# Two-block transformer on one core: bank claims per tile, an earlier closing sum, modulations two tiles on, and another order of the decay work on VectorE

**Profiler page.** How to read it: one execution, slowest core, us unless ns; L and a number is a source line. 1 busy time by engine, 2 the same in 40 slices (tenths; PEclk the granted TensorE clock), 3 DMA queues, 4 the chain that set the end, 5 groups by cost and what they waited for, 6 DMA issues and landing times.

```text
span 1173.5 us, 21791 instructions
## 1 busy us (share of the span) xinstructions
PE 1140.1 (97%) x8982; PEld 1098.6 (94%) x8982; DVE 834.9 (71%) x1295; ACT 618.2 (53%) x935; POOL 148.5 (13%) x110
## 2 busy tenths in 40 slices
PE   7999899999999999999999999999999989999997
PEld 6989899999998889999999897988999989999996
DVE  5767688888785766877777785677546766777766
ACT  5655444435666645444344764855347454555553
POOL 0002100001100003100010000000000032443441
PEclk9999999999999999999999999999999998999999
DMA  8645478776544344888888645354335553555550
GB/s 318 226 152 180 146 248 286 250 254 202 171 134 153 125 157 142 285 276 279 274 259 289 204 148 176 126 168 157 95 107 176 180 163 119 181 182 184 180 162 37
DMA packets 60322, 221.49 MB, mean 189 GB/s; under 512 B 6720, under 2 KB 6976, under 8 KB 59840
## 3 DMA queue, kind: packets, MB, share of 16 engines
q1 hardware_dynamic: 59760, 218.53, 56.7%
q10 hardware_dynamic: 288, 1.05, 0.3%
q0 software_dynamic: 176, 0.52, 0.1%
HBM read 219.03 MB, written 1.05 MB: 188 GB/s over the span
## 4 chain that ended last, share of the span: by engine, by line
PE 85%; DVE 9%; ACT 4%; issue 2%; DMA 1%; SPq 0%; POOL 0%; ACTq 0%; DVEq 0%
PE PS L365 24%; PE PS L366 24%; PE PS L367 24%; PE PS L370 13%; DVE w_lo L1346 2%; ACT w_hi L858 2%; DVE PS L1962 1%; DVE SQ L1654 1%; DMA ARENA<-memT 1%; DVE H_lo L1389 0%; DVE ARENA L1646 0%; ACT ARENA L1078 0%; ACT ARENA L955 0%; DVE SQ L1379 0%; DVE ARENA L1663 0%
## 5 line engine op out<-in xcount | busy, mean ns | idle before, releaser
L1346 DVE TENSOR_TENSOR w_lo<-raw,w_hi 128x1024 fp32r<-128x1024 f32 x325 | 397.9, 1227 | 172.9 <-ACT w_hi L858 172.4
L858 ACT ACTIVATE w_hi<-raw 128x1024 fp32r<-128x1024 f32 x356 | 372.1, 1054 | 145.9 <-PE PS L367 120.5
L365 PE MATMUL PS<-Y_hi,w_hi 128*128 128x256 f32 x1240 | 357.8, 289 | 10.2 <-DVE w_lo L1346 3.4
L366 PE MATMUL PS<-Y_lo,w_hi 128*128 128x256 f32 x1240 | 353.7, 285 | 0.0
L367 PE MATMUL PS<-Y_hi,w_lo 128*128 128x256 f32 x1240 | 353.5, 285 | 0.0
L365 PEld LDWEIGHTS PS<-Y_hi,w_hi 128*128 128x128 f32 x1240 | 240.1, 194 | 15.8 <-issue 6.8
L366 PEld LDWEIGHTS PS<-Y_lo,w_hi 128*128 128x128 f32 x1240 | 240.6, 194 | 0.4 <-issue 0.2
L367 PEld LDWEIGHTS PS<-Y_hi,w_lo 128*128 128x128 f32 x1240 | 240.6, 194 | 0.0
L365 PE MATMUL PS<-H_hi,w_hi 128*128 128x256 f32 x768 | 220.2, 287 | 3.5 <-issue 1.0
L366 PE MATMUL PS<-H_lo,w_hi 128*128 128x256 f32 x768 | 217.3, 283 | 0.0
L367 PE MATMUL PS<-H_hi,w_lo 128*128 128x256 f32 x768 | 217.2, 283 | 0.0
(11 more groups left out here) (240 smaller groups left out, 1351.5 us busy)
## 6 DMA issues: line engine op xcount, KB each, us to landing
raw<-stream SPq DMA_DIRECT2D x404, 512.0 KB, 4.1
ARENA<-memT SPq DMA_DIRECT2D x2, 512.0 KB, 7.7
X<-xT SPq DMA_DIRECT2D x1, 1024.0 KB, 11.2
ARENA<-ctxT SPq DMA_DIRECT2D x1, 1024.0 KB, 5.5
ARENA<-memT SPq DMA_DIRECT2D x1, 1024.0 KB, 9.0
outT<-ARENA SPq DMA_DIRECT2D x2, 512.0 KB, 2.6
CROW<-c_rows SPq DMA_DIRECT2D x1, 512.0 KB, 10.3
ARENA<-c_rows SPq DMA_DIRECT2D x1, 512.0 KB, 12.1
```

The costliest lines, as they stand in the source:

```text
L365: pe.matmul(o, wh, xh, start=start, stop=False, skip_group_check=True)
L366: pe.matmul(o, wh, xl, start=False, stop=False, skip_group_check=True)
L858: act.activation(w_hi[n % RING][:], raw[at][:], ACT.Copy).then_inc(*mark("hi", n))
L1346: dve.tensor_tensor(w_lo[n % RING][:], raw[raw_of("slot", n)][:], w_hi[n % RING][:], ALU.subtract).then_inc(*mark("lo_dve", n))
```

**Timings so far.**

| | us |
|---|---|
| median of 3 runs (lowest, highest) | 1171.83 (1171.35, 1172.26) |
| the profiled execution, its own time | 1174.86 |
| its span, first to last instruction | 1173.5 |
| PE busy, share of the span | 1140.1, 97% |
| PEld busy | 1098.6, 94% |
| DVE busy | 834.9, 71% |
| ACT busy | 618.2, 53% |
| POOL busy | 148.5, 13% |

**Task.**

```
# first block, for layer i in 0, 1 (the feed-forward stages "ffn0" and "ffn1")
x = x + swiglu(rmsnorm(x, ffn_norm[i]), w_gate[i], w_up[i], w_down[i])
def swiglu(h, w_gate, w_up, w_down):
    return (silu(h @ w_gate) * (h @ w_up)) @ w_down        # 1024 -> 2816 -> 1024

# second block: modulation of both token sets, one row of 6*1024 for c and one for c_ctx
sh1x, sc1x, ... = split(silu(c) @ w_ada + b_ada)
sh1c, sc1c, ... = split(silu(c_ctx) @ w_ada + b_ada)
hc = rms_norm(ctx, norm1_g) * (1 + sc1c) + sh1c

# gated linear attention, in both directions, on ctx (states only) and on x
log_a = log_sigmoid(lr @ w2 + b2) / 16
b     = cumsum(log_a) within a chunk
k_dec = k * exp(b_last - b)                                 # the decayed keys
s     = exp(b_last) * s + k_dec^T v

# spatial gating: s = w_s @ layer_norm(vs) + b_s, needs the row sums of w_s for the shift of the norm
```

**Patch.** It has six parts.

1. `gate_up` claims the gate's bank alone before the gate tile, and the up's bank before the up tile.
2. The closing sum `residual_sum` stands between gate and up of column 0 and no longer inside up.
3. `w_o1`, the projection ahead of ffn1, turns its banks by one: (2, 3, 0, 1) in place of (1, 2, 3, 0), so that its last tile is in bank 1.
4. The 16 modulations of ffn0 stand behind columns 2 to 17 and no longer behind columns 0 to 15.
5. In the stage before `w_o1`, DVE takes one more side step before `rank_low`.
6. Decays: in the context's stage the row sums go to banks 6 and 7, DVE does the decayed keys first and the bias instructions after them, and the second transposition on PE and its copy on ACT stand one step later; the scaling of `X` leaves this stage. In the next stage the first direction's keys stand ahead of the second direction's scans, and the scaling of `X` stands there in two halves, at steps 14 and 16.

```diff
-        _now = [_j] if _j < CTX_MODS else []
+        _now = [_j - 2] if 2 <= _j < CTX_MODS + 2 else []
...
-               "w_o1": (1, 2, 3, 0), "lr": (1, 0, 1, 2, 3, 0, 1, 2, 3), "u": (0, 1, 2, 3), "r": (0, 1, 2)}
+               "w_o1": (2, 3, 0, 1), "lr": (1, 0, 1, 2, 3, 0, 1, 2, 3), "u": (0, 1, 2, 3), "r": (0, 1, 2)}
...
-            def gate_up(l, j, ready=None, side=None, within=None):
+            def gate_up(l, j, ready=None, side=None, between=None):
                 p = j % 2
-                claim(2 * p, 2 * p + 1)
+                claim(2 * p)
                 assert n == gate_slot(l, j)
                 tall(PS[:, 2 * p, 0:T], H_of[l], ready)
                 emptied[2 * p] = [("gate", l, j)]
                 if side:
                     side.step()
-                tall(PS[:, 2 * p + 1, 0:T], H_of[l], within=within)
+                if between:
+                    between()
+                claim(2 * p + 1)
+                tall(PS[:, 2 * p + 1, 0:T], H_of[l])
                 emptied[2 * p + 1] = [("g_lo", l, j)]
...
-                claim(4, 5)
+                claim(6, 7)
                 pe.wait_ge(*past("late_in", 1))
...
-                emptied[4] = emptied[5] = [("sg_bias", KC - 1)]
-                yield from transpose_kd(0, CKD, pace, (12, 12))
+                emptied[6] = emptied[7] = [("sg_bias", KC - 1)]
+                yield from transpose_kd(0, CKD, pace, (12, 13))
...
-                yield from transposed_kd(0, pace, (13, 13))
+                yield from transposed_kd(0, pace, (13, 14))
...
                     yield from pace.to(steps[d] + 1)
+                    if s and d:
+                        decayed_keys(1, 0, KD)
                     dve.wait_ge(*past("decay", s, d))
...
                 yield from pace.to(8)
-                dve.wait_ge(*past("sg_rows"))
-                dve.wait_ge(*past("late_in", 1))
-                for c in range(KC):
-                    dve.scalar_tensor_tensor(SB[:, c], PS[:, 4 + c // 4, (c % 4) * P:(c % 4 + 1) * P], gain("sgu_b", c),
-                                             SB[:, c], ALU.mult, ALU.add).then_inc(*mark("sg_bias", c))
                 for d in range(2):
-                    yield from pace.to(8 + d)
                     e = 0 if d else T - 1
...
                 for d in range(2):
-                    yield from pace.to(10 + d)
+                    yield from pace.to(9 + d)
                     decayed_keys(0, d, CKD)
+                yield from pace.to(11)
+                dve.wait_ge(*past("sg_rows"))
...
+                    dve.scalar_tensor_tensor(SB[:, c], PS[:, 6 + c // 4, (c % 4) * P:(c % 4 + 1) * P], gain("sgu_b", c),
+                                             SB[:, c], ALU.mult, ALU.add).then_inc(*mark("sg_bias", c))
...
                 kept_decay(1)
-                decayed_keys(1, 0, KD)
...
                 for d in range(2):
+                    yield from pace.to(14 + 2 * d)
+                    block1_output(d * KC // 2)
                     yield from pace.to(15 + d)
                     kept_scores(d)
...
             ahead(6, side)
+            side.step()
             rank_low(0, AT["ctx_lr"])
-            ahead(5, side)
+            fill()
+            ahead(4, side)
...
-            side = Side(both(context_states(), block1_output()))
+            side = Side(context_states())
```

More of the change, by code:

```diff
@@ L374, in slot, with tall @@
                 return n % RING
-            def tall(o, h, ready=None, within=None, order=range(KC)):
+            def tall(o, h, ready=None, order=range(KC)):
                 nonlocal n
@@ L381, in tall @@
                         pe.wait_ge(*past(*ready[k]))
-                    if within and k == KC - 2:
-                        within()
                     w = slice(k * P, (k + 1) * P)
@@ L523, in ffn @@
             def ffn(l, tail=None):
-                gate_up(l, 0, [("h_lo", l, k) for k in range(KC)], within=lambda: residual_sum(l))
+                gate_up(l, 0, [("h_lo", l, k) for k in range(KC)], between=lambda: residual_sum(l))
                 gate_up(l, 1)
@@ L629, in context_states @@
                 yield from pace.to(6)
-                claim(4, 5)
+                claim(6, 7)
                 pe.wait_ge(*past("late_in", 1))
                 for half in range(2):
-                    last = mm(PS[:, 4 + half].rearrange("p (c q) -> p c q", c=4), ONES, WS[:, 4 * half:4 * half + 4])
+                    last = mm(PS[:, 6 + half].rearrange("p (c q) -> p c q", c=4), ONES, WS[:, 4 * half:4 * half + 4])
                 last.then_inc(*mark("sg_rows"))
-                emptied[4] = emptied[5] = [("sg_bias", KC - 1)]
-                yield from transpose_kd(0, CKD, pace, (12, 12))
+                emptied[6] = emptied[7] = [("sg_bias", KC - 1)]
+                yield from transpose_kd(0, CKD, pace, (12, 13))
                 yield from pace.to(15)
@@ L1623, in block1_end, with block1_output @@
                                  lambda c: SH1(c))
-            def block1_output():
+            def block1_output(first):
                 dve.wait_ge(*past("norm_lo_dve", "norm1", KC - 1))
-                for c in range(KC):
+                for c in range(first, first + KC // 2):
                     dve.scalar_tensor_tensor(X[:, c], X[:, c], gain("final", c), RS[:, 0], ALU.mult,
                                              ALU.mult).then_inc(*mark("x_final", c))
-                    if c % 2:
-                        yield
             def log_decays(s, tmp, pace, steps):
@@ L1681, in context_states @@
                 for d in range(2):
-                    yield from pace.to(10 + d)
+                    yield from pace.to(9 + d)
                     decayed_keys(0, d, CKD)
+                yield from pace.to(11)
+                dve.wait_ge(*past("sg_rows"))
+                dve.wait_ge(*past("late_in", 1))
+                for c in range(KC):
+                    dve.scalar_tensor_tensor(SB[:, c], PS[:, 6 + c // 4, (c % 4) * P:(c % 4 + 1) * P], gain("sgu_b", c),
+                                             SB[:, c], ALU.mult, ALU.add).then_inc(*mark("sg_bias", c))
             def vs_norm():
```

**Estimate beforehand.** PE, busy 97% of the span, bounds the kernel, so only its waits can be won. 9.74 us won less 2.5 lost is 7.2 net: 1174.86 to 1167.7, less 3.0 for the median, 1164.6 us; range 1161.0 to 1169.2.

**After the run.** Run time went down by 0.65%.

The changed kernel takes 1164.67 us (median of 6 runs, 1164.03 to 1165.44), the kernel before 1172.05 us in the same series (1171.35 to 1172.79). The ratio is 0.9935 with a 95% interval from 0.9925 to 0.9945, so 7.4 us faster. The forecast was 1164.6 us. The profiled execution of the changed kernel took 1165.44 us, its span is 1164.1 us.

The account below looks back on a forecast made before the run.

Parts of the forecast that it names:

- Claims per tile, sum and modulations (head of ffn0): Start of ffn0: four PE waits go, 4.10 us won, bounds 1.0 and 4.2.
- The tie between PE and the last low part: First gate tile of ffn0: its eighth piece due at 123.07, low part ready at 123.03; worth -0.1 to 0 us.
- the four waits: PE's waits at ffn0's start, 0.85, 0.35, 1.29 and 0.97 us, each said to have its own cause removed.
- The same modulations late (tail): ffn0's columns 16 and 17: two pairs make DVE late, PE loses 2.5 us, bounds 0 and 4.92.
- Rank, ffn1, linear decays: Waits before the rank's low part, at ffn1's start and for linear attention's keys: 0.9, 1.48 and 1.66 us won.
- Context's decays: Context stage: both transpositions' waits for the decayed keys go, 1.6 us won, bounds 0 and 1.7.
- The cover of banks 6 and 7: Context stage: bias instructions end at 713.8, just before PE's second transposition at 713.96; up to 3 us more without the scalings.
- The modulations were not hidden: Rival for ffn0's last columns: the moved modulations are hidden, 9.74 us won, 1162.1 us; chance 0.13.
- the decay stages paid: Rival said they do not: gains of 0.9, 1.6 and 1.66 us fall out, 1168.8 us; chance 0.17.
- the clock's rival: Waits in ffn0's last columns lower PE's clock: one stretch 1168.0 us, chance 0.06; throughout 1178.8 us, chance 0.04.
- The correction to the timed median: Whole kernel: 3.0 us taken off, since timed runs' median lay that far below the profiled execution's 1174.86 us.

Follow-up runs that it names:

- light passes: Changed kernel with the two DVE passes of each of the last two modulation pairs reading 16 of 1024 elements a partition; 1161.0 us.
- the four positions: Changed kernel with ffn0's modulation pairs at columns 0 to 15, 1 to 16, 2 to 17 (the change) or 3 to 18; 1163.38, 1162.76, 1164.67, 1167.95 us.
- modulations 3 to 18: Changed kernel with the modulation pairs at columns 3 to 18 of ffn0, one column later; 1167.95 us.
- sum in up: Changed kernel with the norm's closing sum back inside the first up tile, ahead of its seventh piece; 1166.57 us.
- claim both: Changed kernel with each gate tile claiming both banks of its column again, in all three feed-forward stages; 1167.0 us.

**Why the prediction was right.**

*Claims per tile, sum and modulations (head of ffn0).* 4.10 forecast, 4.34 measured. The tie between PE and the last low part came out as computed: `H_lo` ends at 121.76 + 0.67 = 122.43, and PE, 21 matmuls behind 119.96, wants it at 122.46. It starts there at 122.48, and the next matmul follows 0.23 us behind in place of 0.12: 0.1 us, the lower end of the tie's bounds. The logarithm, put 3.3 us earlier, came 5.75 - 3.62 + 1.01 = 3.1 us earlier. What was wrong is the sentence that each of the four waits had its own cause removed. The claim has: 0.94 to 1.01 us, with the other two parts undone or in place. The other three are one lag of DVE, and either the earlier sum or the free columns alone take away most of it.

*The same modulations late (tail).* 2.5 forecast, 2.38 measured; 0.5 and 2.0 at the two tiles, 0.61 and 1.77 by the tile starts. Both tiles were named before. The light passes, with the waits of the change's trace, showed that the cause is DVE's time; the four positions showed that its slack is one pair. This was the step to learn from: the change moves two pairs where moving one gives the head's whole gain and costs the tail nothing. The prediction had the numbers for that (a lead of 4.43 us at the up tile, 2.46 a pair) and asked only what two cost.

*Rank, ffn1, linear decays.* 0.9, 1.48 and 1.66 forecast, 0.87, 1.57 and 1.70 measured; undoing each brought its row of before back. The rank's wait is worth 1.07 when undone alone, a little above the bound of 1.0.

*Context's decays.* 1.6 forecast, 1.71 measured. The cover of banks 6 and 7 held without the moved scaling too, by 1.15 us, where the step computed 713.96 - 713.8, 0.2 us. The step counted both edits as causes; the order alone is enough.

*The rivals.* The modulations were not hidden, the decay stages paid, and the clock did not fall in ffn0's tail: 1.00 through the wait of 1.55 us. The prediction counted one low stretch in the kernel before; its trace has a second, of 6.8 us from 983 us on. The Trainium skill, TensorE: Matmul & The Clock Gate, section "What's actually happening", which stood beside the clock's rival, names the throttled state as the default, which activity releases. The trace shows a fall around 951 us, behind a wait of 1.92 us, around 975 us, at one of 2.93, and at the end; at ffn0's late tiles no run shows one, not even behind the 2.48 us of the modulations 3 to 18. So the length of a single wait does not tell whether the clock falls.

*The correction to the timed median.* The forecast took 3.0 us off because the profiled execution lay above the median. The two stages outside the change, 0.62 and 0.98 us, are part of it; the rest was not placed. From 1174.86 us, 7.8 us off for the terms as measured leaves 1167.1, so only 2.4 us were left to take off, and the terms were forecast 0.6 us too small. The two errors cancel: that the forecast of 1164.6 came within 0.1 us of the median is luck, and what the traces bear out is terms that are each right to 0.3 us.

**What to carry to other kernels.**

When work is moved from a place where an engine is late to one where it is early, compute how much the new place can hide and move that much: here one pair was free and the second cost nearly all of its 2.46 us. Edits that relieve the same late engine don't add up, so undo them one by one and in pairs before a gain is put down to one of them. Where two traces agree tile by tile, the distance of tile starts settles terms of half a microsecond that a median of five runs can't.

**What was not expected of the hardware.**

The granted clock in the first columns of ffn2 differs between executions in which the same instructions stand there. After a wait of 2.6 to 2.9 us at the sixth tile the clock fell to 0.50 for 3.4 us in most profiled executions, for 6.8 us in the kernel before and in sum in up, and not at all in claim both (whose edit reaches into ffn2) and the light passes. Sum in up, then light passes with the tile behind the wait and the stretch around it (granted clock third from last):

```profile
975.40:982.10 6.70, 6.06 (x28) 6.06 (x29) 5.82 (x12) 1.81 (x3) 0.00 (x0) 0.50 0.42 147
```

```profile
971.66 0.39 PE L365 MATMUL PS<-Y_hi,w_hi 128*128 128x256 f32 x1 [2.94 <-DVE G_lo L1479]
...
970.00:977.00 7.00, 5.34 (x44) 5.34 (x45) 6.08 (x13) 2.67 (x4) 0.97 (x1) 1.00 0.46 150
```

The wait is the same as in the change (2.93 us), and the clock was not. From the tile ahead of the wait on, the light passes gain 1.46 us against the change and sum in up loses 1.00 (its wait is 0.2 us shorter, and it loses 1.20 behind it), so this can move a time by 2.5 us, more than most terms of the change. That this is what spreads the timed runs of one kernel by 1 to 3 us is likely, but not shown: the other runs have no trace.
